# XT of the triangular inverse transposed from X instead of multiplied, in a recurrence of 16 heads

**Trace summary.** One profiled execution on the slowest core, in us unless ns is written; L12 is line 12 of the kernel. 1 busy time (PEld: TensorE's weight loads), 2 busy tenths in 40 slices (PEclk: granted clock), 3 DMA queues, 4 the chain that ended last, 5 costly groups with the idle time before them and its releaser, 6 DMA issues.

```text
span 2212.5 us, 45347 instructions
## 1 busy us (share of the span) xinstructions
PE 2137.1 (97%) x19810; PEld 1875.0 (85%) x19810; DVE 1461.8 (66%) x2479; ACT 994.5 (45%) x1735; POOL 134.5 (6%) x124
## 2 busy tenths in 40 slices
PE   8999999999999989879989999999999999999999
PEld 3877787878778769768879999999988899999987
DVE  5889888877796744955566767434666656676622
ACT  4225565655525343335444444323666654434311
POOL 0000000000000004233310000000000030000000
PEclk9999999999999999979999999999999999999999
DMA  7631111111323433100132232323211023323232
GB/s 298 127 103 49 31 60 45 45 45 45 134 96 96 152 119 113 41 11 20 35 108 89 93 95 86 94 90 125 77 39 30 20 83 100 95 87 96 89 98 71
DMA packets 60021, 184.26 MB, mean 83 GB/s; under 512 B 7184, under 2 KB 11280, under 8 KB 59824
## 3 DMA queue, kind: packets, MB, share of 16 engines
q1 hardware_dynamic: 59824, 181.37, 26.0%
HBM read 174.73 MB, written 6.62 MB: 82 GB/s over the span
## 4 chain that ended last, share of the span: by engine, by line
PE 80%; DVE 11%; ACT 5%; issue 2%; DMA 1%; POOL 0%; SPq 0%; DVEq 0%; ACTq 0%
PE PS L603 63%; PE PS L788 3%; PE PS L777 2%; DVE ca L2062 2%; PE PS L1148 2%; PE PS L1279 1%; PE PS L797 1%; PE PS L1247 1%; ACT whi L1327 1%; DVE Swk L2492 1%; DVE mx L2488 1%; DVE wlo L1960 1%; ACT Lb L1327 1%; PE PS L1121 1%; PE PS L768 1%
## 5 line engine op out<-in xcount | busy, mean ns | idle before, releaser
L1960 DVE TENSOR_TENSOR wlo<-raw,whi 128x1024 fp32r<-128x1024 f32 (+1 forms) x257 | 309.1, 1205 | 204.7 <-ACT whi L1327 204.4
L603 PE MATMUL PS<-nhi,whi 128*128 128x264 f32 (+1 forms) x2064 | 433.2, 291 | 8.3 <-DVE H L2592 4.1
L603 PE MATMUL PS<-nhi,wlo 128*128 128x264 f32 (+1 forms) x2064 | 419.5, 285 | 1.7 <-POOL wlo L2803 1.7
L603 PE MATMUL PS<-nlo,whi 128*128 128x264 f32 (+1 forms) x2064 | 419.7, 285 | 0.0
L1327 ACT ACTIVATE whi<-raw 128x1024 fp32r<-128x1024 f32 (+3 forms) x322 | 306.4, 953 | 199.5 <-PE PS L603 199.5
L603 PEld LDWEIGHTS PS<-nhi,whi 128*128 128x128 f32 x2064 | 322.7, 191 | 16.7 <-DVE H L2592 4.5
L603 PEld LDWEIGHTS PS<-nhi,wlo 128*128 128x128 f32 x2064 | 322.2, 190 | 2.0 <-POOL wlo L2803 2.0
L603 PEld LDWEIGHTS PS<-nlo,whi 128*128 128x128 f32 x2064 | 322.7, 190 | 0.0
L603 PE MATMUL PS<-hhi,whi 128*128 128x512 f32 x648 | 266.9, 412 | 2.8 <-ACT whi L1327 2.3
L603 PE MATMUL PS<-hhi,wlo 128*128 128x512 f32 x648 | 256.1, 395 | 2.3 <-DVE wlo L1960 2.3
L603 PE MATMUL PS<-hlo,whi 128*128 128x512 f32 x648 | 254.0, 392 | 0.0
(11 more groups left out here) (390 smaller groups left out, 3416.8 us busy)
## 6 DMA issues: line engine op xcount, KB each, us to landing
raw<-in_wall SPq DMA_DIRECT2D x266, 512.0 KB, 3.5
early<-in_wall SPq DMA_DIRECT2D x16, 512.0 KB, 14.8
raw<-in_wall SPq DMA_DIRECT2D x16, 384.0 KB, 3.0
TZ<-g_rows SPq DMA_DIRECT2D x2, 2112.0 KB, 8.0
raw<-in_wall SPq DMA_DIRECT2D x32, 128.0 KB, 2.0
raw<-in_wall SPq DMA_DIRECT2D x16, 256.0 KB, 2.6
g_rows<-gsb SPq DMA_DIRECT2D x8, 328.0 KB
xt<-in_xT SPq DMA_DIRECT2D x2, 1024.0 KB, 8.7
```

The source lines that it names most:

```text
L603: q = e.matmul(out, cuts[a][:, k * P:(k + 1) * P], (hi_, lo_)[b][:, kr, lo:lo + w], start=start and k == 0 and a == b == 0, stop=stop and ...
L1960: e.tensor_tensor(wlo[slot[i]][:, w], room_of(i)[:, w], whi[slot[i]][:, w].bitcast(F32), ALU.subtract).then_inc(*up("lo_dve", i))
```

**Timings so far.**

| what | value |
|---|---|
| time, median of 3 | 2216.19 us |
| span of the profiled execution | 2212.5 us |
| TensorE busy | 2137.1 us (97%) |
| VectorE busy | 1461.8 us (66%) |
| ScalarE busy | 994.5 us (45%) |
| TensorE's share of the chain that ended last | 80% |
| XT product (L777, 64x64), first and last start | 196.7 and 553.0 us |
| X's subtraction (L2207) and XT's (L2210), median each | 687 ns and 687 ns |
| ScalarE's copy of W to Wb, mean in the stretch 333 to 430 us | 598 ns |
| start of level 2's W product in the timeline of the same period as the rows below | 391.51 us |
| start of level 4's X product there, and of X's subtraction behind it | 400.40 and 401.17 us |
| a state step in the chain of waits (L889 and L892) | 0.10 + 0.12 us |
| a table load of ScalarE, mean in the stretch 333 to 430 us | 1283 ns |

**Computes.**

```python
def _rwkv7_scan(r, decay, k, v, kk, b):
    def step(state, inp):
        r_t, w_t, k_t, v_t, kk_t, b_t = inp
        sk = jnp.einsum('bhvk,bhk->bhv', state, kk_t)
        state = (state * w_t[:, :, None, :] - sk[..., None] * b_t[:, :, None, :]
                 + v_t[..., None] * k_t[:, :, None, :])
        return state, jnp.einsum('bhvk,bhk->bhv', state, r_t)
    s0 = jnp.zeros((bsz, h, n, n), jnp.float32)
    _, out = lax.scan(step, s0, xs)
```

**Change tried.** At levels 1 to 4 the product of Wb and XT that gave XT's correction, and its subtraction, are gone. In the step of the next level's W product TensorE first transposes X (four transposes of 128x128 into one bank), and VectorE copies the bank to XT. Level 5 keeps its product and subtraction. VectorE makes the mask product To of the level after next one step earlier. In PERIOD the letters are the same in number (32 f, 20 c, 5 p, 11 s, 10 t) in another order.

```diff
-PERIOD = ("fffpcsfffccstfcfctffpcsfcpstttffffcffcf" "fsctscsfcscfcccptcffcpsffccffstttfsffff")
+PERIOD = ("fffpcsfffccstfcfctffpcsfcpstttfff" "cfcfsctsfcsfcsfcfcfccptcffcpsffccffstttfsffff")
```

```diff
                 for lev in range(1, 6):
-                    bb = pair_of(("W", j, lev), ("W", j, lev))
                     on.wait_ge(*at("To", j, lev))
                     on.wait_ge(*at("X", j, lev - 1))
+                    if lev > 1:
+                        b = bank(("XT", j, lev - 1), ("XT", j, lev - 1))
+                        for t in range(4):
+                            q = e.transpose(PS[:, b, t * P:(t + 1) * P], X[:, 2 * t:2 * t + 2, :].rearrange("p g n -> p (g n)"), ident)
+                        q.then_inc(*up("XT_sum", j, lev - 1))
+                    bb = pair_of(("W", j, lev), ("W", j, lev))
                     crossing(bb, lambda rows, g: To[lev % 2][rows, g, :], lambda rows, g: X[rows, g, :]).then_inc(*up("W_sum", j, lev))
                     yield
...
                     if lev < 5:
                         bb = pair_of(("X", j, lev), ("X", j, lev))
-                    b2 = bank(("XT", j, lev), ("XT", j, lev))
+                    else:
+                        b2 = bank(("XT", j, lev), ("XT", j, lev))
                     on.wait_ge(*at("XT", j, lev - 1))
                     on.wait_ge(*at("W", j, lev))
                     if lev < 5:
                         crossing(bb, lambda rows, g: XT[rows, g, :], lambda rows, g: Wb[rows, g, :]).then_inc(*up("X_sum", j, lev))
-                    beside(b2, lambda rows, g: Wb[rows, g, :], lambda rows, g: XT[rows, g, :]).then_inc(*up("XT_sum", j, lev))
+                    else:
+                        beside(b2, lambda rows, g: Wb[rows, g, :], lambda rows, g: XT[rows, g, :]).then_inc(*up("XT_sum", j, lev))
                     yield
```

```diff
                 for lev in range(1, 6):
+                    if lev > 1:
+                        on.wait_ge(*at("XT_sum", j, lev - 1))
+                        e.tensor_copy(XT[:, :, :], by8(PS[:, banks["XT", j, lev - 1], :])).then_inc(*up("XT", j, lev - 1))
+                    if lev < 5:
+                        on.wait_ge(*(at("W_sum", j, lev - 1) if lev > 1 else at("To_crossed", j)))
+                        off(lev + 1)
                     yield
                     if lev == 1 or lev == 5:
                         yield
                     if lev < 5:
-                        on.wait_ge(*(at("W_sum", j, lev - 1) if lev > 1 else at("To_crossed", j)))
-                        off(lev + 1)
                         on.wait_ge(*at("X_sum", j, lev))
                         e.tensor_tensor(by_bank(X), by_bank(X), crossed_banks([banks["X", j, lev, r] for r in range(2)]),
                                         ALU.subtract).then_inc(*up("X", j, lev))
-                    on.wait_ge(*at("XT_sum", j, lev))
-                    e.tensor_tensor(XT[:, :, :], XT[:, :, :], by8(PS[:, banks["XT", j, lev], :]),
-                                    ALU.subtract).then_inc(*up("XT", j, lev))
+                    else:
+                        on.wait_ge(*at("XT_sum", j, lev))
+                        e.tensor_tensor(XT[:, :, :], XT[:, :, :], by8(PS[:, banks["XT", j, lev], :]),
+                                        ALU.subtract).then_inc(*up("XT", j, lev))
                     yield
```

**Outcome.** The kernel needs nearly the same time, 0.31% more.

The changed kernel is slower. It took 2221.59 us (median of ten, 2217.95 to 2226.57) where the kernel before took 2214.74 us in ten runs (2210.59 to 2217.23). The ratio is 1.0031 with a 95% interval of 1.0021 to 1.0041, about 7 us. The forecast was 2219 us, which was 3 us above the 2216.19 us then on record for the kernel before. Beside the first four experiments one of the 17 executions of the kernel before took 4098.13 us and is left out of the ratios.

The account below looks back on a forecast made before the run. The prediction took TensorE to bound the kernel where the change acts. Over eight periods, 11 us saved (after the extra weights' runs) against 14 us lost to waiting gave +3 us: 2219 us, range 2209 to 2226.

Parts of the forecast that it names:

- the more likely class: Whole kernel: a time within 0.2% of the kernel before, given a chance of 0.43.
- TensorE bounds the eight periods: Recurrence, eight periods: the chain of waits runs between TensorE pieces without a gap, so its instruction time is the time.
- the 16th step would stand ahead of X's subtraction: Behind level 2's W product: TensorE waits some 1.7 us, about 2.4 in two periods; 14 to 15 us over eight.
- the three more runs of weights: Between the levels: ten runs of weights' steps instead of seven, each extra about 0.2 us, 0.6 us a period.
- four transposes cost half of a turn of eight: Four levels: transposes at 0.435 us replace XT products at 0.92 us, saving 1.94 us a period.
- just behind one step of weights: Elsewhere than the 16th step: X's subtraction fits, 1.5 us from X product to next weights against 0.6 + 0.9.

Follow-up runs that it names:

- the first four experiments: Weights' split one step earlier in the changed kernel (ratio 1.0018) and kernel before (1.0058); kernel before with only the transposes and copies (1.0034) or only the new order (1.0053).

**Why the prediction was right in its range and short by 4 us.**

The main cause of the slower time is the new order of the weights' steps. Eight steps make a unit, and with the eighth ScalarE and VectorE split the weights of a later unit into whi and wlo; a period holds 32 steps. The new order puts the end of a unit, the 16th step of each period, between level 2's W product and what TensorE needs next: the subtraction of X and ScalarE's copy of the state. In the trace both engines take their operations in the order in which the program issues them, so whi (1.05 us) passes ahead of that copy, and whi, wlo (1.22 us) and the shift (0.75 us) ahead of that subtraction, and TensorE, which bounds these periods, waits 1.4 us in each middle one. With nearly all columns of that split left out and nothing moved, the changed kernel's middle period fell from 50.09 to 48.95 us and its ratio to the kernel before from 1.0031 to 0.9994; the same omission in the kernel before changed nothing (ratio 1.0005, interval 0.9994 to 1.0016). With the order of the change and none of its transposes the kernel before took 2224.68 us (ratio 1.0053), and the wait was there.

The measured time, 2221.59 us, lies in the range of 2209 to 2226 us. The change was forecast to cost 3 us and cost 7: the more likely class, within 0.2% of before, was missed, and slower by over 0.2% came true, which had a chance of 0.35.

The steps of the prediction:

- That TensorE bounds the eight periods: right. The chain of the kernel before ran through a middle period without leaving TensorE, and every change of order was paid there.
- That the 16th step would stand ahead of X's subtraction and make a wait: right in the middle periods, in place and order of the operations. It was put at 1.7 us there and measured 1.4 us, as the subtraction starts, and the operations follow one another, a little before the durations of the rows have run out (0.60 us after each other, not 0.69). In the last two periods, where ScalarE makes gates, it was put at 2.4 us and measured 2.2 us (the seventh has 5.07 us between W product and next transposes and 2.86 us of work in it), but on another row: the copy of the state, behind whi, a table load (1.28 us) and the gate function on ScalarE, came last, and X was ready before it.
- That the three more runs of weights cost 0.2 us each: right. Each lone step took 0.90 us after as before, against 1.58 us for two in one run.
- That four transposes cost half of a turn of eight, 0.435 us: this is the step that failed, and its term was mis-sized. A group took 0.63 us in the chain at all four levels of a middle period, so the four levels save 4 x (0.92 - 0.63) = 1.16 us a period and not 1.94: 6.2 us too much over eight periods. The reason is the step that was judged to fit "just behind one step of weights". From the start of the X product to the end of its subtraction 1.46 us pass, and TensorE's own work there is 0.62 + 0.90 = 1.52 us, which leaves no time to load X ahead: the weight load of the transposes starts 0.03 us before their first matmul. Where X was early the load began 0.23 us before the matmul and the group took 0.44 us: once in the changed kernel's last period, and in every period of the kernel with the transposes under the old order, whose first group has two steps of weights in front of it.

In numbers, a middle period: 1.16 us saved, 0.6 us for the shorter runs, 1.4 us of wait, together +0.84 us; the traces show 50.09 - 49.16 = +0.93 us. With the wait all but gone, when the split's columns were left out, a middle period took 48.95 us, 0.2 us less than before: so little is left of the saving.

Over eight periods the measured terms are 13 us of wait against 4.5 us saved. That this gives the 8.3 us between the two profiled executions is partly luck, because two things outside the sum nearly cancel there. The changed kernel lost 1.5 us in the first period and 1.2 us in the seventh by a lower clock (below). Against that the kernel before has three waits of 0.7 to 1.1 us between the second and the sixth period, 2.8 us in all, for which the profile names no releaser and which the change does not show. Whether other executions have either is not known. The forecast itself came nearer than its saving deserved, as it had the wait 1 to 2 us too long too.

The other half of the change doesn't stand alone either. With the transposes under the old order the kernel had a ratio of 1.0034 to the kernel before: the XT product used to fill the time in which X was subtracted, and without it TensorE waits for X at three levels. The order is needed to hide what the transposes expose, and what it exposes in turn is the unit's end.

The Trainium skill, "Trainium Architecture — The Big Picture", Inside one NeuronCore, says that each engine has its own instruction stream and meets the others only through semaphores. The trace agrees: X's subtraction, which needs nothing of the split, waited behind it in VectorE's stream (wlo started at 396.75 us, the subtraction at 398.55 us).

**What to carry to other kernels.**

An operation taken off the critical engine may have been the cover for another engine's answer; before it goes, set the time from the start of the product to the end of what depends on it (1.46 us here) against what is left in between. When steps of background work are moved on one engine, look up what the same step drags along on the others: seven of eight steps were free for ScalarE and VectorE, the eighth carried 3 us. And a group of a few instructions that waits for its operand costs more than its share of a long run (0.63 against 0.44 us).

**What the runs showed of the hardware.**

After the wait in the first period and in the seventh, TensorE's granted clock fell to half, the lower of its two levels (1.2 of 2.4 GHz), for about 3 us; after a wait as long as the seventh's (2.0 us idle in one piece) in the eighth period it did not. The windows of the kernel after (us, busy time and instructions of the engines, granted clock, DMA):

```profile
197.00:203.60 6.60, 3.96 (x76) 2.53 (x75) 4.85 (x8) 2.60 (x4) 0.00 (x0) 1.00 0.06 9
203.60:207.20 3.60, 3.59 (x43) 2.52 (x43) 2.37 (x4) 0.60 (x1) 0.00 (x0) 0.53 0.36 134
...
495.00:499.00 4.00, 2.01 (x63) 1.38 (x52) 3.06 (x5) 3.63 (x5) 0.00 (x0) 1.00 0.02 4
...
500.40:503.50 3.10, 3.10 (x43) 2.17 (x41) 1.29 (x2) 1.08 (x2) 0.00 (x0) 0.52 0.00 0
...
545.50:549.50 4.00, 2.14 (x71) 1.53 (x63) 3.06 (x5) 3.50 (x5) 0.00 (x0) 1.00 0.02 4
549.50:553.00 3.50, 3.32 (x54) 2.44 (x54) 1.82 (x3) 1.28 (x4) 0.00 (x0) 1.00 0.00 0
```

Ahead of both falls TensorE had been busy for 60% (3.96 of 6.60 us) and 50% (2.01 of 4.00 us) of a few microseconds, and the fall came when it was at work again. In the first period the transposes, the W product and a step of weights took 1.09 + 1.06 + 1.46 = 3.61 us in the chain, where the same three take 0.63 + 0.62 + 0.90 = 2.15 us at full clock: 1.5 us on top of the wait. In the seventh the transposes, the W product, a state step and a step of weights took 3.45 us against 2.25 us, 1.2 us more. The kernel before showed a full clock (1.00) over its whole first period, in which TensorE had no such wait. The kernel before with the new order alone also showed 1.00 in the first and the last two periods; its longest idle pieces there were shorter, 1.46 and 1.10 us against 1.85 and 2.03 us in the changed kernel. Why one wait brings a fall and another doesn't was not tested.

A lone step of weights between 64x64 products costs 0.2 us more than one in a run. The Trainium skill, "TensorEngine Tiling (Array Packing)", Key Properties, says that a change of the tiling mode drains the engine. The trace agrees in kind: the weights are 128x128, the products around them 64x64, and the toll is paid per run and not per step (0.90 us for one, 1.58 for two, 2.27 for three).
